# Attention tiles beside index scores of a later block, other filler units, and a reordered gate stage

## The edit

The index pairs become one list of 288 slots. Blocks 0 and 1 come alone; then, for i = 0 to 5, the pairs of block i+2 run with the tiles of attention i beside them, one tile to a slot, after 8 slots without a tile ahead of each half. A pair beside a tile always uses PSUM banks 0 and 1, tiles use banks 2 and 3 in turn, and pairs alone take turns between the two. The fillers are now the 16 units of g_a: each is computed in three parts in bank 7 (two of 512 columns and one of the sample's), leaves as tanh in float32 for DRAM, and comes back in the gate stage, where sigmoid is formed as 0.5 (1 + tanh). The units of u and z_b (16) run one after the other behind the v_b branch with their results kept on chip; then 16 units of g_b, between the two branch projections of each column block. The eight z_a units ahead of attention 7 and attentions 6 and 7 keep their form.

```diff
-    spill = nc.dram_tensor("spill", [24, 128, TOK], BF16).ap()
+    gspill = nc.dram_tensor("gspill", [16, 128, TOK], F32).ap()
+    zspill = nc.dram_tensor("zspill", [8, 128, TOK], BF16).ap()
...
-    gts = [ftmp, ftmp2]
+    ga = [gbc[:, 0:1024], gbc[:, 1024:2048]]
...
+    def obank(i, g):
+        return (7, 4) if i >= OWN - 2 and g == 1 else (5, 6)
...
-    units = [0, 1, 1, 1, 2, 2, 3, 4]
-    EARLY = 2
...
+    def pairs_of(b):
+        return [(b, kg, j) for kg in range(b + 1) for j in range(8)]
+
+    slots = [(p, None) for b in (0, 1) for p in pairs_of(b)]
+    phase_at = []
+    for i in range(OWN - 2):
+        phase_at.append(len(slots))
+        tiles, half = attn_tiles(i), 4 * (i + 1)
+        beside = [None] * 8 + tiles[:half] + [None] * 8 + tiles[half:]
+        slots += list(zip(pairs_of(i + 2), beside))
+    phase_at.append(len(slots))
+
+    def pair_num(p):
+        return 8 * gnum[p[:2]] + p[2]
+
+    bank_of, same_bank, tile_ahead, solo_ahead = {}, {}, {}, {}
+    last_in, last_tile, run = {0: None, 2: None}, None, 0
+    for p, t in slots:
+        n = pair_num(p)
+        bank_of[n] = 0 if t is not None or run % 2 == 0 else 2
+        run = 0 if t is not None else run + 1
+        same_bank[n] = last_in[bank_of[n]]
+        last_in[bank_of[n]] = n
+        if bank_of[n] == 2:
+            tile_ahead[n] = last_tile
+        if t is not None:
+            if t[2] == 0:
+                solo_ahead[t] = last_in[2]
+            last_tile = anum[t]
...
+    FILLS, TAIL = 16, 8
+    fills = {1: 2, "p0": 2, "p1": 2, "p2": 2, "p3": 2, "p4": 3, "p5": 3}
...
+        return FM_G + 2 * f if f < FILLS else FM_ZA + f - FILLS
...
+        return (FM_U + m, FM_ZB + m - 8)[m // 8] if m < 16 else FM_G + 2 * (m - 16) + 1
...
-        for f in range(24):
+        for f in range(FILLS):
+            for hf in range(2):
+                sp.wait_ge(fill_act.sem, fill_act.at((f, hf)))
+                sp.dma_start(out=gspill[f][:, hf * 512:(hf + 1) * 512], in_=stgf[hf]).then_inc(out_sp[hf].sem, out_sp[hf].up((f, hf)))
...
-        sp.dma_start(out=uT3, in_=spill[0:8].rearrange("f p t -> p f t")).then_inc(in_z[2].sem, in_z[2].up(0))
...
+        for cb in range(16):
+            if cb < 2:
+                sp.wait_ge(gm_dve.sem, gm_dve.at((OWN - 1, "vn")))
+            else:
+                sp.wait_ge(mix_dve.sem, mix_dve.at(("g", 2 * (cb - 2))))
+            sp.dma_start(out=ga[cb % 2], in_=gspill[cb]).then_inc(in_ga[cb % 2].sem, in_ga[cb % 2].up(cb))
...
-        def idx_scores(i, kg, j):
-            n = 8 * gnum[(i, kg)] + j
-            pa = 2 * (n % 2)
+        def idx_scores(p):
+            i, kg, j = p
+            n = pair_num(p)
+            pa = bank_of[n]
             cols = slice(kg * 512, (kg + 1) * 512)
-            if n >= 2:
-                pe.wait_ge(idx_act.sem, idx_act.at(n - 2))
+            if same_bank[n] is not None:
+                pe.wait_ge(idx_act.sem, idx_act.at(same_bank[n]))
+            if tile_ahead.get(n) is not None:
+                pe.wait_ge(att_act.sem, att_act.at(tile_ahead[n]))
...
+        def fill_part(f, part, c, was):
+
+            n, w3 = NF + f, v3(wfill[f % 3], 16)
+            if c == 0:
+                if part == 0:
+                    pe.wait_ge(in_w[n % 3].sem, in_w[n % 3].at(n))
+                bank7_wait(was)
+            if part < 2:
+                ins = pe.matmul(ps[7][:, 0:512], lhsT=w3[:, c, :], rhs=hT3[:, c, part * 512:(part + 1) * 512], start=(c == 0), stop=(c == 15))
+                if c == 15:
+                    ins.then_inc(fill_pe.sem, fill_pe.up((f, part)))
+                return
+            for cc in range(8 * c, 8 * c + 8):
+                ins = pe.matmul(ps[7][:, 0:1], lhsT=w3[:, cc, :], rhs=hsT[:, cc:cc + 1], start=(cc == 0), stop=(cc == 15))
+            if c == 1:
+                ins.then_inc(proj_pe.sem, proj_pe.up(n))
...
+            if i < OWN - 2:
+                bk = 2 + t % 2
+                if t >= 2:
+                    pe.wait_ge(att_act.sem, att_act.at(n - 2))
+                if kb == 0:
+                    pe.wait_ge(idx_act.sem, idx_act.at(solo_ahead[(i, g, kb)]))
...
-        idx_block(0)
+        idx_scores(slots[0][0])
+        was = None
+        for k, (p, t) in enumerate(slots):
+            after = slots[k + 1] if k + 1 < len(slots) else (None, None)
+            at_k = k - max([x for x in phase_at if x <= k], default=k)
+            i = p[0] - 2
+            if after[1] is not None:
+                att_scores(*after[1])
+            if k and slots[k - 1][1] is not None:
+                att_pv(*slots[k - 1][1])
+            if i >= 1 and at_k == 3:
+                att_out(i - 1, 1)
+            if i >= 0 and at_k == 8 + 4 * (i + 1) + 5:
+                att_out(i, 0)
+            if after[0] is not None:
+                idx_scores(after[0])
+            if p[2] % 2 == 1:
+                idx_sum(*p)
+            if p[0] == 0:
+                for pos in range(oh_in3(k), oh_in3(k + 1)):
+                    compact(pos)
+            for f, part, c in steps_in[k]:
+                if f in ("kT", "S", "PV"):
+                    bank7_wait(was)
+                    if f == "kT":
+                        sample_kT()
+                    elif f == "S":
+                        sample_scores()
+                    else:
+                        sample_pv()
+                else:
+                    fill_part(f, part, c, was)
+                was = (f, part)
+        att_pv(*slots[-1][1])
...
+        def late_unit(m):
+
+            if m < 2:
+                pe.wait_ge(gm_act.sem, gm_act.at((OWN - 2 + m, "gv")))
+            elif m <= 16:
+                pe.wait_ge(proj_act.sem, proj_act.at(NG + m - 2))
+            else:
+                pe.wait_ge(proj_act.sem, proj_act.at(NG + m - 1))
...
+            proj(wbuf4, NG + m, 2 * (m % 2) if m < 16 else 0, 48 + m, sbank=(4, 5)[m // 8] if m < 16 else 6)
+
+        def branch(q):
+
+            cb, br = q // 2, q % 2
+            w3 = v3(wpbuf[q % 2], 8)
+            bk = (4, 2)[br]
+            pe.wait_ge(in_wp[q % 2].sem, in_wp[q % 2].at(q))
...
+                pe.wait_ge(mix_dve.sem, mix_dve.at(("g", q - 2)))
...
+                    pe.matmul(ps[bk + hf][:, 0:512], lhsT=w3[:, c, :], rhs=src3[:, c, hf * 512:(hf + 1) * 512], start=(c == 0), stop=(c == 7))
+            ins.then_inc(br_pe.sem, br_pe.up(q))
+
+        late_unit(0)
+        vb_mix(OWN - 2)
+        late_unit(1)
+        vb_mix(OWN - 1)
+        for m in range(2, 16):
+            late_unit(m)
+        for cb in range(16):
+            branch(2 * cb)
+            late_unit(16 + cb)
+            branch(2 * cb + 1)
...
+            act.activation(out=stgf[part], in_=ps[7][:, 0:512], func=AF.Tanh, scale=0.5).then_inc(fill_act.sem, fill_act.up((f, part)))
...
+        act.activation(out=tbl[:, 0:1], in_=epsc[:, 0:1], func=AF.Exp)
+        for k, (p, t) in enumerate(slots):
+            relu(p)
+            if t is not None:
+                exp_tile(t)
+            if p[2] == 0 and k:
+                score_copy(*slots[k - 1][0][:2])
+            for f, part in out_in[k]:
+                if f in ("kT", "S"):
+                    sample_out(f)
+                else:
+                    fill_out(f, part)
+        score_copy(OWN - 1, OWN - 1)
...
+        iterate_to(0, NIT)
+        mask(0)
+        setup(1)
+        for i in range(OWN - 2):
+            if i == 2:
+                iterate_to(i + 1, 1)
+                sample_probs()
+            if i == 3:
+                sample_result()
+            iterate_to(i + 1, (3, 4, 7, 8, 9, 9)[i])
+            normalise(i, 0)
+            if i < 3:
+                iterate_to(i + 1, k_of[i + 1] + 1)
+            if i < 2:
+                iterate_to(i + 1, (11, 13)[i])
+                normalise(i, 1)
+                iterate_to(i + 1, k_of[i + 1] + 1)
+                iterate_to(i + 1, NIT)
+                mask(i + 1)
+            else:
+                iterate_to(i + 1, NIT)
+                normalise(i, 1)
+                mask(i + 1)
+                out_copy(i, 1)
+            setup(i + 2)
...
+        for cb in range(16):
+            dve.wait_ge(in_ga[cb % 2].sem, in_ga[cb % 2].at(cb))
+            dve.wait_ge(br_pe.sem, br_pe.at(2 * cb))
+            if cb >= 1:
+                dve.wait_ge(mix_dve.sem, mix_dve.at(("mix", cb - 1)))
...
+                cols = slice(hf * 512, (hf + 1) * 512)
+                ins = dve.scalar_tensor_tensor(out=ftmp[:, cols], in0=ga[cb % 2][:, cols], scalar=1.0, in1=ps[4 + hf][:, 0:512], op0=ALU.add, op1=ALU.mult)
+            ins.then_inc(mix_dve.sem, mix_dve.up(("g", 2 * cb)))
+            dve.wait_ge(br_pe.sem, br_pe.at(2 * cb + 1))
+            dve.wait_ge(proj_act.sem, proj_act.at(NG + 16 + cb))
+            for hf in range(2):
+                cols = slice(hf * 512, (hf + 1) * 512)
+                ins = dve.tensor_tensor(out=ftmp2[:, cols], in0=ps[2 + hf][:, 0:512], in1=ftmp2[:, cols], op=ALU.mult)
```

(92 more changed lines are left out.)

349 lines of the change are left out of this document (151 added, 198 removed).

## The program it belongs to

```python
h = rmsnorm(x) @ w_in          # q, k, v, q_idx, w_idx, k_idx, z_a, u, v_b, z_b, g_a, g_b
# branch a, for each block of 128 queries
s = einsum('bthd,bsd->bths', q_idx, k_idx) * IDX_DIM ** -0.5      # 16 index heads
score = einsum('bths,bth->bts', relu(s), w_idx)
idx = top_k(where(s_pos <= q_pos, score, -inf), 256)
o_a = softmax(q @ k[idx] * HEAD_DIM ** -0.5) @ v[idx]             # 8 heads, 2 kv heads
# branch b
vn = layernorm(gelu(v_b)) ; o_b = gelu(u) * (tril(W_s) @ vn + b)
y_a = (o_a * silu(z_a)) @ w_proj_a ; y_b = (o_b * silu(z_b)) @ w_proj_b
out = rmsnorm(x + (sigmoid(g_a) * y_a + sigmoid(g_b) * y_b) @ w_out)
```

## Baseline

| | before |
|---|---|
| time, median of 3 | 1658.72 us (1638.35 to 1792.57) |
| profiled execution | 1637.74 us |
| its span on the slowest core | 1636.6 us (1630.9 to 1636.6 over the cores) |
| TensorE busy | 1520.8 us, 93% |
| ScalarE busy | 762.6 us, 47% |
| VectorE busy | 866.1 us, 53% |
| chain that ended last | TensorE 83%, ScalarE 6%, VectorE 4%, issue 3%, DMA 3% |

### One profiled run, no edit

How to read it: one execution, slowest core, us unless ns; L and a number is a source line. 1 busy time by engine, 2 the same in 40 slices (tenths; PEclk the granted TensorE clock), 3 DMA queues, 4 the chain that set the end, 5 groups by cost and what they waited for, 6 DMA issues and landing times.

```text
span 1636.6 us, 29707 instructions; the slowest of 8 cores (1630.9 to 1636.6 us)
## 1 busy us (share of the span) xinstructions
PE 1520.8 (93%) x10786; PEld 751.1 (46%) x10786; DVE 866.1 (53%) x1472; ACT 762.6 (47%) x1160; POOL 157.3 (10%) x313
## 2 busy tenths in 40 slices
PE   5899989999987889989999999999999999999997
PEld 2566645544533343425344355454444444444443
DVE  3877720125777888887968688526611111111334
ACT  3766613100258788998889883473211011011112
POOL 1222231000010000000000000101111110110000
PEclk9999999999999899999999999999999999999999
DMA  8988646333142010110211213952276674433442
GB/s 179 284 257 252 195 98 117 65 66 63 28 78 39 1 21 20 21 27 13 40 21 21 39 21 61 163 166 63 34 128 118 117 121 78 78 66 51 164 165 110
DMA packets 41534, 149.30 MB, mean 91 GB/s; under 512 B 5657, under 2 KB 6188, under 8 KB 35119
## 3 DMA queue, kind: packets, MB, share of 16 engines
q0 software_dynamic: 28032, 89.68, 29.6%
q1 hardware_dynamic: 13362, 57.72, 11.3%
HBM read 192.97 MB, written 25.18 MB: 133 GB/s over the span
## 4 chain that ended last, share of the span: by engine, by line
PE 83%; ACT 6%; DVE 4%; issue 3%; DMA 3%; POOL 0%; DVEq 0%; ACTq 0%; POOLq 0%; SPq 0%
PE psall L853 25%; PE psall L928 10%; PE psall L1143 7%; PE psall L893 7%; PE psall L1156 7%; PE psall L715 6%; PE psall L1079 3%; PE psall L1019 3%; PE psall L1002 3%; PE psall L1003 3%; PE psall L909 3%; ACT arena L1275 2%; DVE arena L1748 2%; ACT arena L1292 2%; DMA arena<-wkvki 2%
## 5 line engine op out<-in xcount | busy, mean ns | idle before, releaser
L853 PE MATMUL psall<-arena 128*128 128x512 bf16 x1824 | 439.1, 377 | 1.3 <-DVE arena L1522 1.3
L1748 DVE TENSOR_SCALAR_CACHE_REDUCE arena<-arena 128x512 uint8<-128x512 f32 (+7 forms) x128 | 334.2, 2611 | 14.2
L1275 ACT ACTIVATE arena<-psall 128x1024 bf16<-128x1024 f32 x288 | 281.5, 1027 | 34.3 <-PE psall L893 33.9
L928 PE MATMUL psall<-arena 128*128 128x512 bf16 x768 | 206.8, 381 | 0.8 <-DMA arena<-wfm 0.8
L893 PE MATMUL psall<-arena 128*128 128x512 bf16 x576 | 174.1, 386 | 28.6 <-ACT arena L1275 26.0
L1895 DVE TENSOR_TENSOR arena<-psall,arena 128x512 f32<-128x512 f32 x64 | 41.2, 685 | 274.7 <-PE psall L1144 274.7
L1292 ACT ACTIVATE arena<-psall 128x512 bf16<-128x512 f32 x288 | 169.2, 597 | 25.7 <-PE psall L1003 9.5
L1387 ACT ACTIVATE arena<-psall 128x512 f32<-128x512 f32 x32 | 19.1, 597 | 309.7 <-PE psall L860 309.7
L715 PE MATMUL psall<-arena 128*128 128x512 bf16 x512 | 145.3, 384 | 13.5 <-ACT arena L1210 9.7
L853 PEld LDWEIGHTS psall<-arena 128*128 128x128 bf16 x1824 | 114.2, 96 | 93.3 <-issue 1.8
L860 PE MATMUL psall<-arena 128*128 128x1 bf16 x891 | 147.2, 165 | 0.0
(11 more groups left out here) (299 smaller groups left out, 1703.5 us busy)
## 6 DMA issues: line engine op xcount, KB each, us to landing
arena<-x_all SPq DMA_DIRECT2D x40, 1024.0 KB, 8.0
arena<-wfm POOLq DMA_DIRECT2D x80, 512.0 KB, 6.6
arena<-wout POOLq DMA_DIRECT2D x16, 512.0 KB, 7.8
y_own<-arena POOLq DMA_DIRECT2D x8, 1024.0 KB, 4.6
spill<-arena SPq DMA_DIRECT2D x24, 256.0 KB, 5.2
arena<-spill SPq DMA_DIRECT2D x3, 2048.0 KB, 17.2
knew<-arena POOLq DMA_DIRECT2D x32, 128.0 KB, 5.7
vnew<-arena POOLq DMA_DIRECT2D x32, 128.0 KB, 6.6
```

Source lines behind the costliest of these rows:

```text
L853: pe.matmul(ps[pa + hf][:, 0:512], lhsT=w3[:, c, :], rhs=hT3[:, c, hf * 512:(hf + 1) * 512], start=(c == 0), stop=(c == 15))
L928: pe.matmul(ps[banks[hf]][:, 0:512], lhsT=w3[:, c, :], rhs=hT3[:, c, hf * 512:(hf + 1) * 512], start=(c == 0), stop=(c == 15))
L1275: act.activation(out=Rb[n % 4], in_=psall[:, pa * 512:(pa + 2) * 512], func=AF.Relu).then_inc(idx_act.sem, idx_act.up(n))
L1748: v = done(dve.tensor_scalar(out=jnk3[:, 0:span], in0=accs[i % 2][:, 0:span], scalar1=TC[:, k:k + 1], scalar2=None, op0=ALU.is_ge, op1=ALU ...
```

## A guess before measuring

ScalarE was taken to set the pace up to attention 6, its own work of about 425 us the floor. Terms 301, 134, 35 and 10 made 480 against 513 us, so 1638 - 33 = about 1604 us, range 1572 to 1648.

## Timing with the edit

The edit cost 1.4% of the run time.

The changed kernel took 1666.63 us (median of 16 executions, 1663.85 at the lowest) beside 1639.42 us for the kernel before (median of 16, 1636.56 at the lowest). The ratio is 1.0141, 95% interval 1.0109 to 1.0173: slower, beyond the noise, by less than 2%. The profiled execution has a span of 1665.6 us on its slowest core against 1636.6 before, 29.0 us more.

The account below looks back on a forecast made before the run.

Parts of the forecast that it names:

- 480 us for all slots: From about 440 us to the start of attention 6: paired slots 301, slots alone 134, exposed outputs 35, VectorE 10; 513 before.
- the 45 us that it added on top of both: In the slots: 35 us for mostly exposed copies and tanh outputs, and 10 us for VectorE's static order.
- The slot without a tile: In the merged list, the 120 slots alone take about 1.12 us each, 134 us.
- The slot with a tile: One pair of banks: relu 1.03, two wide matmuls 0.46, two handovers of 0.15, exp hidden; 1.79 us, 301 for 168.
- Copies and tanh outputs: In the slots, copies (21 us) and 32 tanh outputs (19 us) are mostly exposed on ScalarE, 35 us.
- VectorE's order: In the slots, VectorE's static order places normalising between bisection passes; 10 us added.
- ScalarE sets the pace before: From about 440 us to attention 6 before, ScalarE works 403 of 513 us; the rest is lost where stages alternate.
- The way to the other side: Fillers or late VectorE passes lengthen the paired slot to 2.2 us: 69 us more, kernel about 1673 us.
- The late stages at zero: In the gate stage TensorE runs at 99% before; units moved there cost what they cost elsewhere, so zero change.

## Review

### Why the prediction was wrong

It gave 1604 us, 1572 to 1648, a gain of 33 us; 1666.3 was measured, slower than the kernel before by less than 2%. The main cause of the measured outcome is the order and the banks that tie relus and index scores together in the merged list of pairs and tiles, so that ScalarE stands idle in front of relus for 123.7 us where it was 35.7 before. With the relu of a pair beside a tile cut in two halves, and nothing else changed, the kernel took 1640.3 us instead of 1666.3, nearly the 1637.0 of the kernel before beside it, and with the summing matmuls moved one slot later too it took 1630.5. Against the forecast's own sum, 480 us for all slots, 529.9 were measured, and two terms failed: the slot without a tile, by 66 us, and the slot with one, by 28.5; the 45 us that it added on top of both are to be set against that.

- **The slot without a tile (forecast 1.12 us, 134 for 120; measured mean 1.67, 200.3).** This is the step that failed outright. The forecast gave these slots a little less than the pace of a late index block before (1.18 us) and did not read the new order of TensorE's queue. There the sums of a pair wait for its relu ahead of the scores after next, so that ScalarE idles up to 0.85 us in every second slot; with the sums one slot later the kernel took 1650.7 us, 16 less, and these slots 186.9 us. The twelve slots directly ahead of a first tile took 41 us of the 200.3: a tile's first scores stand ahead of the next pair's and wait for the last relu, 2.34 us where nothing else waits, and VectorE holds three of them longer, up to 9.6 us. The 16 slots of block 1 took 29.9 us beside two fillers. Only the order of the sums and one of VectorE's waits were changed by a run; the rest is read from the trace.
- **The slot with a tile (forecast 1.79 us, 301 for 168; measured median 1.91, 329.5 in all).** The mechanism was right, a closed loop through one pair of banks, and one term of its sum was too small. The two wide matmuls were put at 0.46 us, which is close to their spacing in a full stream (0.43); on a closed loop the time from the start of the first to the end of the second counts, 0.59 us, and 0.13 us more in each slot are 22 us. The handovers were estimated at 0.15 us each without a row behind it; over all these slots their medians are 0.14 and 0.15. Some slots take up to 2.6 us, which makes the mean 1.97. The Trainium skill, "TensorE: Matmul & The Clock Gate", section "Single matmul latency", has an isolated matmul of 512 columns at (398 + 512) / 2.4 = 379 ns at the full clock; the trace agrees, at 0.38 us beside a spacing of 0.215. The Trainium skill, "Perfetto Trace Analysis", section "Matmuls", advises letting independent matmul groups rotate through PSUM banks so that the read-out of one overlaps the next; the 26 us that came back with halves agree.
- **Copies and tanh outputs (forecast 35, mostly exposed).** Beside a tile they are mostly hidden in the gap of the loop: the 47 slots that hold one have the same median, 1.91 us. What they cost in the slots without a tile was not separated.
- **VectorE's order (forecast 10).** The allowance was too small. One wait of 6.8 us alone came from bank 7, which the sample's attention and the fillers share while VectorE does a block's setup first; with those two operations put ahead, the kernel took 1658.4 us, 8 less. Masks cost TensorE 5.6 us more in two waits within the slots, and 4.0 and 3.6 us in front of attentions 6 and 7, where no such wait was before: in front of attention 6 VectorE stands idle for 18 us until the last tile of attention 5 is done, then normalises, and then takes 2.1 us for the mask.
- **ScalarE sets the pace before (forecast: 33 us of idle time to win).** Half right. With 96 us of TensorE's unit work left out of the kernel before it took only 22 us less, and in the last index block, 69 us then, ScalarE was busy for 66.9, so it does stand close behind. But TensorE is close to full as well, 70.8 of 79 us in that block with all its work, and that bounds what tiles beside pairs can win: with the relu in halves, a slot with a tile takes 1.75 us of TensorE work without a gap, while a pair (1.18) and a tile (0.63) one after the other took 1.81. At 168 slots this is 10 us, an estimate from these figures. The relus stood still for 158 us for attentions 0 to 5 before, although 168 tiles at 0.63 us need only 106, and how much of the 52 us between could be won is not shown, as 64 wide matmuls of two units (some 14 us at 0.215) stood there too. The repairs gave back 26, 16 and 8 us when each was made alone, and the first two 36 together.
- **The way to the other side.** The prediction saw a longer loop of 2.2 us by fillers or late VectorE passes, and 1673 us. The total was near; the reason was so in part only. The loop was 1.91 us, and with the same 96 us of TensorE work left out of the fillers, the slots with a tile fell by 7 of 329.5 us. VectorE did come late, but for the slots ahead of a first tile.
- **The late stages at zero.** Nearly right: 686.1 us before and 687.6 after, from attention 6 on; 3.5 us more were lost directly ahead of it, where TensorE waits 4.0 us for the mask.

What stays open: all three repairs weren't run together. With the first two, TensorE still waits 24.5 us for VectorE's masks and results between the first and the last relu; how much of that is on the path, and what the order of a first tile's scores costs, no run separated.

### What to carry to other kernels

When two streams of work are laid side by side, count the buffers on the loop between the engines and write that loop out in latencies, from start to end of each instruction plus the handovers; the spacing of a full stream is too short for it (0.43 against 0.59 us here). Read the new queue order once more for every wait that now stands in front of work that was already free to run, at the seams between two kinds of slots too. And before merging two stages, check what each engine does in either: here TensorE was nearly full in both, and side by side took about as long as one after the other (1.75 against 1.81 us).

### What the runs showed of the hardware

Two ScalarE instructions in a row overlap in the records: a relu of 1024 columns lasts 1.02 us but the next instruction starts 0.92 us after it, and exps of 0.59 to 0.60 us come 0.47 to 0.52 us apart when nothing holds them. So cutting a relu of 1024 in two of 512 cost ScalarE only 0.05 us a slot (starts 0.50 and 0.47 us apart, together 0.97, against 0.92), so halving cost little of what it gave back. The Trainium skill, "ScalarE: Activation LUTs", section "What ACT_TABLE_LOAD costs", says that ACTIVATEs back to back overlap by about 93 ns; the trace agrees, at 0.10 us.

After TensorE had stood idle for 6.84 us its next wide matmuls came 0.43 us apart instead of 0.215, for more than 2 us; the granted clock from 675.5 to 678.5 us was 0.50, the lower of its two levels, 1.2 of 2.4 GHz. Behind the wait for attention 6's mask the granted clock of the stretch from 975 to 980 us was 0.55 in the records. In the slots as a whole the clock was higher in the changed kernel than before (0.99 against 0.95), and it was slower all the same.
